# Sixteen key units multiplied as plain f32 by unsplit queries instead of as three split products

**Trace summary.** How to read it: one execution, slowest core, us unless ns; L and a number is a source line. 1 busy time by engine, 2 the same in 40 slices (tenths; PEclk the granted TensorE clock), 3 DMA queues, 4 the chain that set the end, 5 groups by cost and what they waited for, 6 DMA issues and landing times.

```text
span 1134.2 us, 11719 instructions; the slowest of 8 cores (1101.5 to 1134.2 us)
## 1 busy us (share of the span) xinstructions
PE 1010.0 (89%) x4350; PEld 616.8 (54%) x4350; DVE 791.9 (70%) x822; ACT 608.2 (54%) x671; POOL 420.8 (37%) x213
## 2 busy tenths in 40 slices
PE   2849999878888779999989998899999999999996
PEld 1527977544544345545675554455555555555453
DVE  5737458687948878858437789657667588987665
ACT  3237410334535456737426675656566567776663
POOL 3114421246461653422103344523333245554342
PEclk9869999979998887878889999988888899999999
DMA  9551422573669787968409999989889799999994
GB/s 283 166 151 58 149 112 75 159 246 120 233 217 297 254 276 232 326 243 294 180 6 315 340 343 328 344 288 317 301 293 331 264 340 324 342 341 335 344 337 157
DMA packets 41104, 285.35 MB, mean 252 GB/s; under 512 B 5053, under 2 KB 5597, under 8 KB 8059
## 3 DMA queue, kind: packets, MB, share of 16 engines
q1 hardware_dynamic: 37608, 265.13, 68.8%
q0 software_dynamic: 2288, 12.25, 3.4%
q10 hardware_dynamic: 1152, 7.23, 2.1%
HBM read 282.76 MB, written 1.82 MB: 251 GB/s over the span
## 4 chain that ended last, share of the span: by engine, by line
PE 50%; DVE 8%; DMA 5%; issue 4%; ACT 3%; POOL 2%; DVEq 0%; ACTq 0%; POOLq 0%
PE ps L950 49%; DVE ring_l L1680 6%; DMA ring<-in_w 5%; ACT hi_tail L698 2%; POOL ring_l L661 2%; PE ps L1208 1%; DVE h L1365 1%; DVE ta_l L1365 0%; POOL gwx L636 0%; DVE h L1374 0%; DVE tg L1365 0%; DVE m_ssd L1365 0%; DVE mix_h L1377 0%; ACT nat L698 0%; ACT junk L895 0%
## 5 line engine op out<-in xcount | busy, mean ns | idle before, releaser
L698 ACT ACTIVATE hi_tail<-ring 128x1024 fp32r<-128x1024 f32 x416 | 434.9, 1058 | 236.0 <-PE ps L950 202.3
L1680 DVE TENSOR_TENSOR ring_l<-ring,hi_tail 128x1024 fp32r<-128x1024 f32 x308 | 457.3, 1523 | 124.6 <-ACT hi_tail L698 122.2
L661 POOL TENSOR_TENSOR ring_l<-ring,hi_tail 128x1024 fp32r<-128x1024 f32 x108 | 290.7, 2694 | 444.3 <-ACT hi_tail L698 444.2
L950 PE MATMUL ps<-hi_tail,ta_h 128*65 128x512 f32 x320 | 138.7, 433 | 5.3 <-POOL ring_l L661 3.4
L950 PE MATMUL ps<-hi_tail,ta_l 128*65 128x512 f32 x320 | 136.4, 426 | 0.0
L950 PE MATMUL ps<-ring_l,ta_h 128*65 128x512 f32 x320 | 136.3, 426 | 0.0
L950 PE MATMUL ps<-hi_in,xp_h 128*112 128x512 f32 (+2 forms) x192 | 71.6, 373 | 41.9 <-POOL ring_l L588 21.1
L950 PE MATMUL ps<-hi_tail,hid_h 128*65 128x512 f32 x256 | 101.6, 397 | 6.8 <-POOL ring_l L661 4.6
L950 PE MATMUL ps<-ring_l,hid_h 128*65 128x512 f32 x256 | 100.7, 393 | 0.0
L950 PE MATMUL ps<-hi_tail,hid_l 128*65 128x512 f32 x256 | 100.6, 393 | 0.0
L588 POOL TENSOR_TENSOR ring_l<-ring,hi_in 128x1024 fp32r<-128x1024 f32 (+1 forms) x24 | 51.4, 2142 | 119.1 <-ACT hi_in L698 119.0
(11 more groups left out here) (341 smaller groups left out, 1507.3 us busy)
## 6 DMA issues: line engine op xcount, KB each, us to landing
ring<-in_w SPq DMA_DIRECT2D x236, 1024.0 KB, 8.3
ring<-in_w_mem SPq DMA_DIRECT2D x4, 1024.0 KB, 7.2
xp_t<-in_xp_t SPq DMA_DIRECT2D x4, 920.0 KB, 14.8
xn<-in_xn ACTq DMA_DIRECT2D x4, 920.0 KB
ring<-in_w_bc SPq DMA_DIRECT2D x4, 528.0 KB, 7.0
xn<-in_mem_n ACTq DMA_DIRECT2D x2, 1024.0 KB
mem_t<-in_mem_t POOLq DMA_DIRECT2D x1, 2048.0 KB, 9.9
ring<-in_cache_kt SPq DMA_DIRECT2D x2, 1024.0 KB, 7.6
```

The source lines that it names most:

```text
L661: pool.tensor_tensor(ring_l[sl][:, w], ring[sl][:, w], hi_tail[i % HB_TAIL][:].bitcast(F32), ALU.subtract).then_inc(s.lo_p, 1)
L698: act.activation(out, in_, func, **kw).then_inc(sm, 1)
L950: return pe.matmul(bank_ap, lhsT, rhs, start=start, stop=stop, skip_group_check=share)
L1680: v.tensor_tensor(ring_l[sl][:, w], ring[sl][:, w], hi_tail[i % HB_TAIL][:].bitcast(F32), ALU.subtract).then_inc(s.lo_v, 1)
```

**Starting point.**

| | before |
|---|---|
| median of 3 runs | 1130.12 us (1117.36 to 1142.9) |
| profiled execution: span of its slowest core, core 4 | 1134.2 us |
| spans of the eight cores | 1101.5 to 1134.2 us |
| mean granted clock, median of cores 0-3 / 4-7 | 0.965 / 0.921 |
| TensorE matmul busy | 1010.0 us (89%) |
| VectorE busy | 791.9 us (70%) |
| ScalarE busy | 608.2 us (54%) |
| GpSimd busy | 420.8 us (37%) |
| mean DMA rate | 252 GB/s |

**Task.**

```python
k = (rmsnorm(mem, g_mem) @ w_k).reshape(b, m, XA_HEADS, XA_HEAD_DIM)
q = (rmsnorm(h, g_xa) @ w_q).reshape(b, t, XA_HEADS, XA_HEAD_DIM)
s = einsum('bthd,bmhd->bhtm', q, k) * XA_HEAD_DIM ** -0.5
prob = softmax(s, axis=-1)
```

**Change tried.** Key units are no longer rounded or split. TensorE multiplies each as it lies in its slot, as f32, by the first 64 columns of an unsplit query tile `tb_f`: four f32 matmuls a unit, which add up in the same 64 rows. VectorE writes `tb_f` with one copy per head. The orders of split work in ScalarE's and VectorE's programs are shifted to match.

```diff
-ROUNDED = [n for n in range(U_OUT, N_UNIT) if n not in OTHERS]
+KEY_UNITS = [u_k(i) for i in range(16)]
+ROUNDED = [n for n in range(U_OUT, N_UNIT) if n not in OTHERS and n not in KEY_UNITS]
...
+        tb_f = at("tb_f", [P, KT, R], A_PO + 8320)
...
         def tail_end(n):
-            return 2 * ROUNDED.index(n) + 1
+            return 2 * sum(i <= n for i in ROUNDED) - 1
...
             def nat_out(m, last, rows, scale=None):
-                hi_to(tail_end(last) + 5)
+                hi_to(tail_end(last) + (5 if last < U_Q + 12 or last > U_MN else 0))
...
+            def key_unit(n, bank, k0):
+                pe.wait_ge(*arrived(n))
+                for kk in range(4):
+                    i = mm(ps[0:OWN, bank, :], tb_f[:, k0 + kk, 0:OWN], slot(n)[:, 512 * kk:512 * kk + 512], kk == 0, kk == 3)
+                    if kk % 2:
+                        i.then_inc(s.used, 1)
...
-                unit(u_k(i), HB[m % 4], pairs(tb_h, tb_l, 4 * hd), R, True, True)
+                key_unit(u_k(i), HB[m % 4], 4 * hd)
...
             def query(n):
                 cp(t_bf[:, w], turned(TB[n % 2], R)[:, :, OWN])
-                nat_turned(n, tb_h[:, w, :], tb_l[:, w, :])
+                cp(tb_f[:, w, :], turned(TB[n % 2], R), s.nat_ev)
             for n in range(4):
-                lo_to(tail_end(U_Q + 4 * n + 3) + 3)
+                lo_to(tail_end(U_Q + 4 * n + 3) + (3 if n < 3 else 0))
...
             for i in range(16):
-                lo_to(tail_end(u_k(i)) + 3)
...
             probabilities(0)
+            lo_to(tail_end(u_k(15)) + 3)
             softmax(1)
```

**Forecast.** The prediction took TensorE to bound the key stage: 4.8 us more for the f32 units less 1.8 us given back, 3 us (0.3%) more. It expected 1132 us, between 1114 and 1149 us, with 0.89 for within 2%.

**Effect.** The edit cost 0.7% of the run time.

| | before | after |
|---|---|---|
| median of 20 runs each | 1119.92 us (1114.58 to 1184.91) | 1128.05 us (1119.71 to 1141.3) |
| ratio after/before | | 1.007, 95% interval 1.0044 to 1.0097 |
| profiled execution: span of its slowest core | 1134.2 us (core 4) | 1127.2 us (core 5) |
| granted clock of that core | 0.909 | 0.957 |
| matmul busy, that core | 1010.0 us | 988.7 us |

The change costs 0.7% (0.44 to 0.97%), some 8 us of 1120 (4.9 to 10.9). The two profiled executions seem to say the opposite, because before's slowest core ran at a lower granted clock than any core of after.

The account below looks back on a forecast made before the run.

Parts of the forecast that it names:

- The step that missed: Key stage, TensorE's price for a unit: eight f32 records 3.6 us against 3.30 us, 0.3 us more, 4.8 us in all.
- What was given back: Both ends of the key stage: ScalarE's extra rounding ahead of the copy to `nat`, 0.92 us each, goes away, 1.8 us.
- the splitting lay beside the path: Key stage: removing 32 roundings on ScalarE and 32 subtractions on VectorE and GpSimd mostly adds idle time to those engines.
- The chance of a full clock: Key stage: f32 products drawing a full clock instead of 0.81 would win back up to 15 us; a small chance.
- the rival of the lower level: Key stage: f32 records at the clock's lower level throughout, up to 7.2 us a unit, 45 us more; slower by over 2%: 0.06.

**Why the prediction was right, and where its sum was off.**

The forecast was no change beyond 2%, 3 us slower; the kernel became 0.7% slower (interval 0.44 to 0.97%, about 8 us), and 1128.05 us lies in the range. The sum had the right sign and less than half the size. That 1132 us came within 4 us is partly luck: it stood on a median of 3 runs, 1130 us, where 20 runs gave 1120 (and 1130 + 3 is 1133, not 1132), so a start 10 us too high made up for a step 5 us too small.

- **Main cause: a key unit costs TensorE 0.67 us more as plain f32.** The four f32 matmuls of 128x512 are eight records and took 3.58 us; the twelve fp32r products they replace took 2.91 us at the same granted clock of 1. Over 16 units that is 10.7 us. With the f32 products alone, and all rounding and subtraction still done beside them, the stage grew by 10.5 us and the kernel by 1.02% (0.49 to 1.54%). With three more fp32r products in each of the old units, 0.69 us a unit, the kernel lost just as much, 1.01% (0.40 to 1.62%).
- **The step that missed was this term's size.** The forecast took 0.3 us a unit, 3.6 - 3.30, 4.8 us in all. Its 3.6 us came from a short f32 group early in the kernel, its 3.30 us from the middle of the key stage, both on core 4. On core 1 of the same execution, with clock 1.00 in the key stage, the old unit took 2.91 us. Two durations of TensorE were subtracted that belong to different clocks. The window of the f32 group on core 4 (clock, DMA share and GB/s last) says so:

```profile
344.00:348.00 4.00, 4.00 (x14) 1.44 (x14) 3.13 (x7) 0.98 (x3) 0.43 (x1) 1.00 0.96 270
```

The clock is 1.00 around the f32 group, and on the same core it was 0.81 in the middle of the key stage. Nor would the forecast's two numbers have done at 0.81: the forecast itself reckoned, for its slower case, that an f32 unit then takes 3.6 / 0.81 = 4.4 us, and the variant with one f32 matmul of four left out bears it out, with 3.30 us for six records at 0.81, or 4.4 us for eight (an estimate from it). Against 3.30 us that is 1.1 us a unit. So the term is 0.67 us at full clock, about 1.1 us at 0.81, and 0.3 us at neither.

- **What was given back was mis-sized too, 1.8 us against 4.2.** The forecast had ScalarE's extra rounding ahead of the copy of a unit's result at both ends of the stage. With the f32 products but the old splitting TensorE waited 2.8 us there, after the change 0.8 us: 2.0 us, as foreseen. Not foreseen was the clock behind the wait: the last scores took 7.19 instead of 8.88 us, their window's clock being 1.00 instead of 0.83, 1.7 us more. And the old units had waited 0.5 us for a remainder, which the longer f32 units hide. So 10.7 - 2.0 - 1.7 - 0.5 = 6.5 us, within the measured 4.9 to 10.9, and close to the 6.8 us between the mean spans of cores at a granted clock of 0.95 or more. In the stage alone the sum is 7.5 us, as measured, since one of the two ends (1.0 us) lies ahead of it. The 4.2 us is read from traces; no run separated its parts, and none changed the wait alone, so that the shorter wait kept the clock up is likely but not shown.
- **That the splitting lay beside the path was right, but for that 0.5 us and the two ends.** With and without it the first thirteen f32 units took the same 61.2 us, though VectorE was busy 39.5 us in the one case and 13.2 in the other. Those engines only became idle.
- **The clock neither paid nor punished the f32 units.** The chance of a full clock (faster) and the rival of the lower level (slower, 1175 us) both stayed away: the stage's middle ran at 1.00 after the change on seven of the eight cores (the eighth lost 1.7 us in it), and on six of the eight cores it had done so before. The forecast had read one of the two cores at 0.81. (Its 80 us for the stage were short too: on that core the stage took 95.9 us.)

The f32 price itself follows from how the unit is laid out. All four contracted tiles went to the same 64 output rows, one after another. With every second tile in the other 64 rows the same eight records took 1.87 us instead of 3.58, the stage fell from 92.9 to 69.2 us, and the kernel went to 0.9959 of the old one (0.9895 to 1.0022), which alone shows no gain; on cores at a granted clock of 0.95 or more its mean span was 1091.3 us, against 1115.7 for the changed and 1108.9 for the old kernel. With one of four matmuls left out the stage fell by 13.7 us, of 13.8 us of TensorE's work taken away. So until a unit is down to some 3 us, nothing but TensorE sets this stage; then the loads come near, at a DMA share of 0.91 and, in the faster variant, 0.98. Whether fp32r products would gain as much from both halves of the output rows was not tried; they work on 65 columns of the queries, not 64.

The Trainium skill's page "FP8 and Floating Point Precision", TensorE Precision Notes, says a true f32 product is four passes of the array. The trace agrees in size: one f32 matmul of 512 columns took two records that started 0.43 us apart, 0.85 us together, 3.7 times the 0.23 us at which fp32r products of that shape followed one another. The Trainium skill's page "TensorEngine Tiling (Array Packing)", Theoretical Speedup, gives up to 2x where one dimension of a matmul is at most 64, as the 64 query columns are here; 3.58 / 1.87 = 1.9 agrees.

**What to carry to other kernels.**

Subtract two TensorE durations only where the windows beside them show the same granted clock; on eight cores it differs from core to core in one execution (some 0.81 on two and near 1.00 on six in this stage), so read the term again on another core. Dropping a split saves TensorE nothing by itself: one f32 matmul costs more than three fp32r products of the same shape, 0.89 against 0.73 us here, unless the freed half of the output rows is used. And taking away split work that runs beside TensorE wins only what TensorE waits for: here the rounding ahead of a copy, 2.0 us.

**What the runs showed of the hardware.**

**A lower granted clock costs f32 matmuls more than fp32r products.** From a granted clock of 1.00 to 0.81, six f32 records of 128x512 went from 2.72 to 3.30 us (1.21 times, which is 1 / 0.81 within 2%), and twelve fp32r products of the same shape from 2.91 to 3.30 us (1.13 times). Why the fp32r products lose less is not shown.

**A short wait of TensorE was often followed by a lower clock.** With the f32 products but the splitting kept, the first two f32 units stand behind a wait of 1.5 us. They took 8.7 us on cores 0, 1, 4 and 5 and 7.01 us on the other four; core 0 and core 3:

```profile
485.55 8.71 PE ps L953 x16
```

```profile
474.45 7.01 PE ps L953 x16
```

Core 0's window of that stretch shows a mean of 0.86 (third from the right):

```profile
485.00:497.00 12.00, 11.33 (x34) 4.12 (x35) 6.99 (x8) 5.22 (x7) 3.13 (x2) 0.86 0.62 216
```

After the change, where the wait was 0.5 us, all eight cores took 7.01 us. The last scores of the stage, the same 32 records, stand behind a wait of 1.3 us in the kernel before and with the splitting kept, and of 0.3 us after the change; they took 8.87 to 8.96 us on every core of the first two and 7.19 us on every core of the last. So the longer wait went with up to 1.7 us more in the records behind it, about its own length again. It is not the only thing that does: on core 5 after the change 24 records in the middle of the stage, behind no wait, took 7.12 us instead of 5.45.
